# The order of the hi and lo products in the FFN and output projections

**Trace summary.** How to read it: one execution, slowest core, us unless ns; L and a number is a source line. 1 busy time by engine, 2 the same in 40 slices (tenths; PEclk the granted TensorE clock), 3 DMA queues, 4 the chain that set the end, 5 groups by cost and what they waited for, 6 DMA issues and landing times.

```text
span 791.6 us, 11285 instructions
## 1 busy us (share of the span) xinstructions
PE 785.2 (99%) x4248; PEld 672.4 (85%) x4248; DVE 588.9 (74%) x728; ACT 455.3 (58%) x597; POOL 48.6 (6%) x77
## 2 busy tenths in 40 slices
PE   9999999999999999999999999999999999999997
PEld 9998888888888888888888897888788888888886
DVE  6986897656578998878887877766788666666664
ACT  7679765676345654454545758767455545354444
POOL 0220331000000000000000041400000000000000
PEclk9999999999999999999999999999999999999999
DMA  8645545443446454554544552444445545454521
GB/s 329 241 174 195 197 181 213 154 160 138 181 160 213 156 209 167 206 202 175 204 167 159 185 198 90 153 164 156 140 147 221 206 166 199 172 205 169 208 106 53
DMA packets 21860, 140.85 MB, mean 178 GB/s; under 512 B 3394, under 2 KB 3522, under 8 KB 5826
## 3 DMA queue, kind: packets, MB, share of 16 engines
q1 hardware_dynamic: 21682, 140.13, 49.1%
q10 hardware_dynamic: 144, 0.26, 0.1%
HBM read 139.33 MB, written 1.05 MB: 177 GB/s over the span
## 4 chain that ended last, share of the span: by engine, by line
PE 99%; DVE 1%; ACT 0%; issue 0%
PE pp L1621 24%; PE pp L1582 18%; PE pp L1586 18%; PE pp L1585 18%; PE pp L1623 12%; PE pp L1740 1%; PE pp L1766 1%; PE pp L1753 1%; PE pp L1729 1%; PE pp L1910 1%; PE pp L1895 1%; PE pp L1902 0%; PE pp L1899 0%; PE pp L1803 0%; PE pp L1675 0%; PE pp L1687 0%
## 5 line engine op out<-in xcount | busy, mean ns | idle before, releaser
L980 DVE TENSOR_TENSOR wlo<-raw,whi 128x2048 fp32r<-128x2048 f32 x129 | 296.4, 2299 | 83.9 <-ACT whi L541 83.4
L541 ACT ACTIVATE whi<-raw 128x2048 fp32r<-128x2048 f32 x129 | 246.6, 1912 | 96.5 <-PE pp L1586 81.0
L1621 PE MATMUL pp<-ahilo,whi 128*128 128x512 f32 x832 | 261.9, 396 | 0.1
L1623 PEld LDWEIGHTS pp<-ahilo,wlo 128*128 128x128 f32 x832 | 156.3, 188 | 36.7
L1623 PE MATMUL pp<-ahilo,wlo 128*128 128x256 f32 x832 | 163.5, 278 | 0.0
L1582 PE MATMUL pp<-whi,ahilo 128*128 128x512 f32 (+1 forms) x336 | 133.9, 398 | 0.0
L1586 PE MATMUL pp<-whi,ahilo 128*128 128x512 f32 (+1 forms) x336 | 130.5, 388 | 0.0
L1585 PE MATMUL pp<-wlo,ahilo 128*128 128x512 f32 (+1 forms) x336 | 130.3, 388 | 0.0
L1621 PEld LDWEIGHTS pp<-ahilo,whi 128*128 128x128 f32 x832 | 128.3, 189 | 2.0 <-DVE wlo L980 0.3
L797 ACT ACTIVATE qk<-pp 128x512 f32<-128x512 f32 x44 | 26.3, 599 | 118.5 <-PE pp L1623 118.3
L1582 PE MATMUL pp<-whi,ahi 128*128 128x512 f32 (+1 forms) x228 | 89.2, 391 | 0.0
(11 more groups left out here) (247 smaller groups left out, 814.2 us busy)
## 6 DMA issues: line engine op xcount, KB each, us to landing
raw<-in_slabs SPq DMA_DIRECT2D x125, 1024.0 KB, 4.8
raw<-in_slabs SPq DMA_DIRECT2D x2, 832.0 KB, 4.4
first<-in_first SPq DMA_DIRECT2D x2, 768.0 KB, 7.8
first<-in_first SPq DMA_DIRECT2D x3, 384.0 KB, 4.6
raw<-in_slabs SPq DMA_DIRECT2D x2, 576.0 KB, 3.7
raw<-in_slabs SPq DMA_DIRECT2D x2, 512.0 KB, 10.1
out<-gg SPq DMA_DIRECT2D x3, 256.0 KB, 2.1
xa<-in_final_norm_g SPq DMA_DIRECT2D x1, 512.0 KB, 6.3
```

The costliest lines, as they stand in the source:

```text
L541: e.activation(whi[slot][:, :], raw[slot][:, :], ACT.Copy).then_inc(hi_ready, 1)
L980: e.tensor_tensor(wlo[slot][:, :], raw[slot][:, :], whi[slot][:, :].bitcast(f32), ALU.subtract).then_inc(lo_ready, 1)
L1621: e.matmul(out[:, m, :], w[m][0], act[:, k, :], start=k == 0, stop=False, skip_group_check=True)
L1623: ins = e.matmul(out[:, m, 0:SEQ], w[m][1], act[:, k, 0:SEQ], start=False, stop=k == KD - 1, skip_group_check=True)
```

**Starting point.**

| what | value |
|---|---|
| time, median of 3 | 793.52 (793.29 to 793.99) |
| span of the profiled execution (its own time is not listed apart) | 791.6 |
| TensorE matmul busy | 785.2 (99%), 4248 instructions |
| weight loads busy (they overlap the matmuls) | 672.4 (85%) |
| VectorE busy | 588.9 (74%) |
| ScalarE busy | 455.3 (58%) |
| granted TensorE clock, mean | 1.000 |
| share of the chain that ended last: 512-column line L1621, 256-column line L1623 | 24%, 12% |

**Computes.**

```python
# first block
x = x + jnp.einsum('bsd,de->bse', merged, w_out[l])
h = rmsnorm(x, norm2_g[l])
up = causal_dwconv(jnp.einsum('bsd,df->bsf', h, w_up[l]), ffn_conv_w[l], ffn_conv_b[l])
act = jax.nn.gelu(up) * jnp.einsum('bsd,df->bsf', h, w_gate[l])
x = x + jnp.einsum('bsf,fd->bsd', act, w_down[l])
...
# second block
x = x + y @ w_out[l]
h = rmsnorm_2(x, ffn_norm_g[l])
x = x + (jax.nn.silu(h @ w_gate[l]) * (h @ w_up[l])) @ w_down[l]
```

**Modification.** In each slab of `feature_pairs`, the loop over the eight chunks is split in two: the first loop asks for each chunk and forms its two 512-column products, the second goes over the chunks again and forms the 256-column products. The products, operands and banks are the same, and so is the number of instructions. The callers, and the signal at the end of a slab, are untouched.

```diff
             def feature_pairs(out, slot, ready, act=ACT2):
 
+                def tiles(k):
+                    return [weights(slot, k, slice(P * m, P * m + P), WIDE) for m in range(2)]
+
                 for k in range(KD):
                     ready(k)
-                    w = [weights(slot, k, slice(P * m, P * m + P), WIDE) for m in range(2)]
-                    for m in range(2):
-                        e.matmul(out[:, m, :], w[m][0], act[:, k, :], start=k == 0, stop=False, skip_group_check=True)
-                    for m in range(2):
-                        ins = e.matmul(out[:, m, 0:SEQ], w[m][1], act[:, k, 0:SEQ], start=False, stop=k == KD - 1,
+                    for m, w in enumerate(tiles(k)):
+                        e.matmul(out[:, m, :], w[0], act[:, k, :], start=k == 0, stop=False, skip_group_check=True)
+                for k in range(KD):
+                    for m, w in enumerate(tiles(k)):
+                        ins = e.matmul(out[:, m, 0:SEQ], w[1], act[:, k, 0:SEQ], start=False, stop=k == KD - 1,
                                        skip_group_check=True)
                 return ins
```

**Outcome.** Change in run time: +0.19%.

The changed kernel takes 795.07 us (median; 794.66 to 795.75) against 793.50 us before, a ratio of 1.0019 with a 95% interval of 1.0011 to 1.0026. It is slower by about 1.6 us, and whether that is more or less than 0.2% stays open.

A forecast was written before the change was run, and what follows sets the result against it. The prediction took TensorE to bound the kernel where the change acts. Waits losing 1.4 us less a pace gain of 1.5 us came to about zero, giving 793.8 us, range 791.5 to 797.0 us.

The forecast's parts named there:

- TensorE sets the time where the change acts: In the reordered product loops, matmuls run almost back to back at the full granted clock, so TensorE bounds the time.
- the weight split holds TensorE up nowhere: Where the change acts, neither the weight split on VectorE and ScalarE nor the transfers were said to delay TensorE.
- The waits cost 1.4 us: Waits for activations, requested with only 512-column products between, in both output projections and first FFN slabs: 1.4 us lost.
- The first output projection: Its slab was to end near 237.8 us instead of 236.95 us, some 0.8 us later, through waiting for activations.
- The other three slabs together: Second block's first projection and first slab of each FFN: 0.6 us of waits together, estimated by the same reasoning.
- The pace gains 1.5 us: Over 416 groups of two 512-column and two 256-column products, 0.693 us instead of 0.697 us each: 1.5 us gained.
- a lean to the slow side: Whole kernel: small pace gain, sure waits; slower by over 0.2% given 0.28, faster by over 0.2% given 0.20.
- The strongest way to a slower kernel: In the product groups, wide stay 0.235 us, narrow rise to 0.120 us: group 0.71 us, time about 800 us.

**Why the prediction was near, and which terms were mis-sized.**

The main cause of the outcome: in four of the 52 slabs TensorE asks for its activations chunk by chunk while VectorE is still making them. In the old order each chunk's two 256-column products came between two requests and covered the waits; in the new one all sixteen are held back, TensorE idles, and everything behind the wait comes later by as much. In the first up slab of a block, for example, that is 0.34 us: 0.23 us of waiting and 0.11 us until TensorE is back at its pace. With the new order in these four slabs alone the kernel took 795.60 us against 793.55 us, all of the loss; with the old order in them and the new one in the other 48 it took 793.22 us; with that order and, in the four slabs, the eight narrow products of chunks 0 to 3 moved back ahead of the late chunks 4 to 7 it took 793.53 us.

**TensorE sets the time where the change acts: right.** Its waits went straight into the time: the four slabs grew by 2.08 us in the trace, and the kernel that changed them alone by 2.05 us. That the weight split holds TensorE up nowhere there had one exception, the wait for low weights in block two told below.

**The waits cost 1.4 us: right in kind, too small.** The first output projection was put at 0.8 us and cost 0.85 us (6.45 to 7.30 us). That it came so near is in part luck: the forecast let the slab end 2.83 us after the activations of chunks 6 and 7, at the time at which the old order had them (234.99 us, 4.49 us after the slab's start). In the run TensorE waited for the sum that its transposes turn and then for chunk 4, until 3.43 us after the start, and still had 3.87 us of products and restart behind that; chunks 6 and 7 were there 4.15 us after the start, before it came to them. Both ways give about 7.3 us. The other three slabs together were put at 0.6 us, without being worked out one by one, and cost 0.55 + 0.34 + 0.34 = 1.23 us. In each first up slab 0.11 of the 0.34 us is the restart described at the end, which the estimate did not have. In the second block's first output slab a wait that was there already, for the next slab's low weights (the last narrow pair starts at 584.29 us and the next slab at 584.81 us, 0.52 us later where 0.23 or 0.24 us is usual, so about 0.28 us), vanished inside the longer slab; its length of 7.29 us is that of the first, 7.30 us. The slab behind it became 0.11 us shorter with that, which the forecast did not have either.

**The pace gains 1.5 us: the step that failed in size.** It took the pace of long runs of one width, 0.227 and 0.120 us, for the whole of the new order: 3.6 ns for each of 416 groups of two wide and two narrow products. (From the rows that it names the pure order costs 0.694 us a group and not 0.693, which is 3.2 ns and 1.3 us; that slip is small beside the error.) The runs do reach that pace (an up slab after wide products takes 5.54 us), but a run of wide products right after narrow ones takes 3.65 us where it takes 3.63 us after wide ones, and the down products take 5.46 us after a narrow run where they took 5.45 us. Here these changes of width, once per slab, eat most of what the old order paid for its eight in each slab. Measured over 16 slabs, the gain is 0.11 us, or 0.33 us for the 48 slabs without waits, not 1.5.

**The sum.** 1.4 less 1.5 gave no change and 793.8 us with a lean to the slow side; 2.08 less 0.33, and less the 0.11 us of the slab in block two, gives +1.64 us, and the time was 795.07 us, +1.57 us. Both terms had the right sign, and both errors, 0.7 and 1.2 us, went the same way. The time lies within the range of 791.5 to 797.0 us because that is wide beside either term, and not because the two cancelled.

**The strongest way to a slower kernel, wide products that stay at 0.235 us and narrow ones that rise to 0.120 us, about 800 us (its own figures give about 799): only half came.** Narrow products did rise to 0.120 us, but wide ones fell to 0.227 us, so the group is no dearer than it was.

**What to carry to other kernels.**

Before reordering a loop that asks for its input piece by piece, list which work stands between the requests: work that needs nothing new is what hides the next wait. Moved behind the last request it leaves the wait bare, and the idle time, with the restart after it, is the price; the moved work itself is done once in either order. A reordering for pace can be kept to the passes in which all inputs are long there; here that needs one flag. A pace read from long uniform runs is a bound for a new order and not its price: here each change from narrow to wide products cost 0.01 to 0.03 us again.

**What the runs showed of the hardware.**

A wait costs TensorE more than its length. In the first up slab of the changed kernel, the timeline cut to narrow windows gives the starts of single products:

```profile
257.74 0.50 PE L1623 MATMUL pp<-ahilo,whi 128*128 128x512 f32 x1
...
258.31 0.62 PE L1623 MATMUL pp<-ahilo,whi 128*128 128x512 f32 x2
```

One more product lies between these two starts, at 258.08 us (258.31 less 0.227). So the product that was released at 257.74 us is followed after 0.34 us and not after 0.227 us: the 0.11 us are lost although the data was there, as both products take the same chunk. In the timeline of all engines the weight load of the released product also starts at 257.74 us, so it had not been made ahead. The kernel before shows the same behind its wait of 0.28 us for low weights in block two: the two wide products at 584.81 us last 0.74 us together in the record, where the pairs at the starts of other slabs last 0.61 to 0.63 us.

With the granted clock at the upper of its two levels, 2.4 GHz (1.000 of full speed before, 0.999 after), products of 512 columns follow each other in 0.227 us and products of 256 columns in 0.120 us: 13 to 14 ns over columns divided by clock in both widths (213.3 and 106.7 ns). The Trainium skill's page "TensorE: Matmul & The Clock Gate", section "Wait — 56ns, not 53.3ns?", gives a fixed cost of about 2.5 ns and 215.7 ns for 512 columns. This kernel's products, f32 in the record and each with its own weight load, do not reach that; the measurement decides here, and no run shows what makes the difference.
